# A hybrid attention and SwiGLU block on eight cores: the first and the last two V blocks computed weight by weight, the first loads reordered, the forget logits ahead of the last two V blocks

**Profile.** One profiled execution on the slowest core, in us unless ns is written; L12 is line 12 of the kernel. 1 busy time (PEld: TensorE's weight loads), 2 busy tenths in 40 slices (PEclk: granted clock), 3 DMA queues, 4 the chain that ended last, 5 costly groups with the idle time before them and its releaser, 6 DMA issues.

```text
span 396.5 us, 4846 instructions; the slowest of 8 cores (391.5 to 396.5 us)
## 1 busy us (share of the span) xinstructions
PE 370.5 (93%) x1734; PEld 294.9 (74%) x1734; DVE 307.6 (78%) x353; ACT 248.9 (63%) x356; POOL 74.5 (19%) x68
## 2 busy tenths in 40 slices
PE   5599999999999989999998899998869999999994
PEld 5488878888888668876876687876747888788873
DVE  2657623846777986988789999999968999988993
ACT  1568433745556735654676897774857777677771
POOL 2187400000050761231445100000201000000001
PEclk9699999999999978999999999999969999999998
DMA  6999520740251882544738999999999999999921
GB/s 176 340 332 322 181 80 0 230 143 0 106 160 53 249 257 78 179 141 160 212 108 255 262 224 292 326 332 342 339 299 310 338 338 337 303 327 338 339 108 53
DMA packets 25544, 88.91 MB, mean 224 GB/s; under 512 B 2984, under 2 KB 3240, under 8 KB 25512
## 3 DMA queue, kind: packets, MB, share of 16 engines
q1 hardware_dynamic: 23616, 84.42, 66.4%
q10 hardware_dynamic: 1904, 4.18, 3.9%
HBM read 88.06 MB, written 0.52 MB: 223 GB/s over the span
## 4 chain that ended last, share of the span: by engine, by line
PE 53%; DVE 23%; ACT 9%; issue 7%; DMA 6%; SPq 0%; DVEq 0%; POOLq 0%; ACTq 0%; POOL 0%
DVE w_lo L966 12%; PE acc L1423 7%; PE acc L1417 7%; PE acc L1420 6%; PE acc L386 5%; PE acc L387 5%; PE acc L388 5%; DMA gate_bias<-in_b_branch 3%; ACT w_hi L743 3%; PE turn_ps L1489 3%; DMA raw<-in_weights 3%; PE wide L1400 2%; PE wide L1405 2%; PE wide L1399 2%; ACT fk L828 2%
## 5 line engine op out<-in xcount | busy, mean ns | idle before, releaser
L966 DVE TENSOR_TENSOR w_lo<-raw,w_hi 128x1024 fp32r<-128x1024 f32 x54 | 75.2, 1412 | 10.4 <-ACT w_hi L743 10.1
L966 DVE TENSOR_TENSOR w_lo<-raw_keys,w_hi 128x1024 fp32r<-128x1024 f32 x49 | 65.7, 1366 | 4.6 <-ACT w_hi L743 4.0
L743 ACT ACTIVATE w_hi<-raw 128x1024 fp32r<-128x1024 f32 x56 | 57.4, 1055 | 3.9 <-DMA raw<-in_weights 3.7
L743 ACT ACTIVATE w_hi<-raw_keys 128x1024 fp32r<-128x1024 f32 x50 | 51.2, 1053 | 0.7 <-PE acc L1423 0.6
L386 PE MATMUL acc<-w_hi,xg 128*128 128x512 f32 (+1 forms) x80 | 30.8, 385 | 7.2 <-DVE w_lo L966 7.2
L1237 POOL TENSOR_SCALAR stat<-stat 128x1 f32<-128x1 f32 x3 | 3.0, 989 | 159.7 <-ACT merged L960 91.1
L1296 POOL TENSOR_TENSOR prob<-prob,inv 128x1024 f32<-128x1024 f32 x11 | 20.8, 1893 | 56.1 <-DVE inv L1092 56.1
L387 PE MATMUL acc<-w_lo,xg 128*128 128x512 f32 (+1 forms) x80 | 30.5, 382 | 0.0
L388 PE MATMUL acc<-w_hi,xg 128*128 128x512 f32 (+1 forms) x80 | 30.5, 381 | 0.0
L966 DVE TENSOR_TENSOR w_lo<-raw_heads,w_hi 128x1024 fp32r<-128x1024 f32 x24 | 28.2, 1220 | 1.7 <-ACT w_hi L743 1.3
L1417 PE MATMUL acc<-w_hi,hT_hi 128*128 128x512 f32 x88 | 29.5, 417 | 0.0
(11 more groups left out here) (227 smaller groups left out, 848.1 us busy)
## 6 DMA issues: line engine op xcount, KB each, us to landing
raw<-in_weights SPq DMA_DIRECT2D x56, 512.0 KB, 8.9
raw_keys<-in_weights SPq DMA_DIRECT2D x50, 512.0 KB, 18.5
raw_heads<-in_weights SPq DMA_DIRECT2D x24, 512.0 KB, 19.1
raw_tail<-in_weights SPq DMA_DIRECT2D x10, 512.0 KB, 18.4
raw<-in_x_rows SPq DMA_DIRECT2D x8, 512.0 KB, 13.9
x_in<-in_x_blocks SPq DMA_DIRECT2D x6, 512.0 KB, 14.2
gate_bias<-in_b_branch ACTq DMA_DIRECT2D x6, 256.0 KB, 8.4
x_in<-in_x_blocks SPq DMA_DIRECT2D x4, 256.0 KB, 10.8
```

Of the source, the lines that this page charges most:

```text
L743: act.activation(out, in_, ACT.Copy).then_inc(signal, 1)
L966: dve.tensor_tensor(out, whole, f32(high), ALU.subtract).then_inc(signal, 1)
```

**Old kernel.**

| | before |
|---|---|
| time, median of 3 runs | 403.36 us (397.98 to 430.32) |
| profiled execution, its own time | 398.38 us |
| span of the slowest core in it | 396.5 us (cores 391.5 to 396.5) |
| PE (TensorE) busy | 370.5 us, 93% of the span |
| DVE (VectorE) busy | 307.6 us, 78% |
| ACT (ScalarE) busy | 248.9 us, 63% |
| POOL (GpSimd) busy | 74.5 us, 19% |
| DMA | 88.91 MB, mean 224 GB/s |

**Task.**

```python
def rmsnorm(x, g):
    xf = x.astype(jnp.float32)
    r = lax.rsqrt(jnp.mean(xf * xf, axis=-1, keepdims=True) + EPS)
    return (xf * r).astype(x.dtype) * g
...
def fox_attention(q, k, v, logf):
    ...
    cum = jnp.cumsum(logf, axis=1)
    ...
        sc = jnp.einsum('bqhd,bkhd->bhqk', qi, k).astype(jnp.float32) * scale
        bias = cqi[..., :, None] - cum_k[:, :, None, :]
        ...
        sc = jnp.where(mask[None, None], sc + bias, -jnp.inf)
        p = jax.nn.softmax(sc, axis=-1)
        return jnp.einsum('bhqk,bkhd->bqhd', p.astype(v.dtype), v)
...
def reference(...):
    b, s, _ = x.shape                      # 1, 1024; D_MODEL = 1024
    ...
    for l in range(DEPTH):
        h = rmsnorm(x, g_mix_pre[l])
        z = h @ w_in[l]
        (fq, fk, fv, flog, sq, sk, sv, mq, glog) = jnp.split(z, split_idx, axis=-1)

        logf = jax.nn.log_sigmoid((flog + b_fgate[l]).astype(jnp.float32))
        y_fox = fox_attention(fq..., fk..., fv..., logf) @ w_o_fox[l]
        ...
        y_swa = swa_sink_attention(q_s, k_s, v_s, sinks[l]) @ w_o_swa[l]
        ...
        y_mem = memory_cross_attention(mq..., mem_n, w_mem_kv[l]) @ w_o_mem[l]

        gates = jax.nn.sigmoid(glog + b_branch[l]).reshape(b, s, N_BRANCH, D_MODEL)
        merged = gates[:, :, 0] * y_fox + gates[:, :, 1] * y_swa + gates[:, :, 2] * y_mem
        x = x + rmsnorm(merged @ w_out[l], g_mix_post[l])

        h = rmsnorm(x, g_ffn_pre[l])
        a, c = jnp.split(h @ w_ffn_in[l], 2, axis=-1)
        x = x + rmsnorm((jax.nn.silu(a) * c) @ w_ffn_out[l], g_ffn_post[l])
    return x
```

**Patch.**

- The first two V blocks are computed together: for each weight piece, both blocks take their products with it, each into its own accumulator. The same is done for the last two, where each of the first three pieces is given free as soon as both blocks have used it.
- The order of the first loads and splits is: weight 0, first halves of x blocks 0 and 1, weight 1, second halves of both, weights 2 and 3, x block 2.
- The constants come in two loads: the gains' columns at the start, the rest (and the masks, key rows, bias and sinks) behind the splits of weights 2 and 3. VectorE waits for them later, GpSimd for the rope tables too.
- Both forget logits come ahead of the last two V blocks. The first part of their chain on ScalarE stays with them, and the rest, with all of VectorE's part, comes behind the copies of the last two V blocks and ahead of the queries.
- The warm-up at the start has 23 matmuls instead of 18.

```diff
--- before.py
+++ after.py
@@ -56,7 +56,7 @@
 REFILL_LAG = 1
 MERGE_LAG, FFN_LAG = 2, 2
 EARLY_UNITS = 6
-WARM_UP = (18, 8)
+WARM_UP = (23, 8)
 
 POOL_PIECES = (29, 32, 35)
 ACC = 3
@@ -66,6 +66,8 @@
 GAINS = ("g_mix_post", "g_ffn_pre", "g_ffn_post")
 
 SMALL = dict(ident=(0, 128), rope=(128, 384), sel=(384, 392), g_pre=(392, 400), g_mem=(400, 408))
+
+FACTORS, MATRICES = slice(392, 408), slice(0, 392)
 
 SMALL_EARLY = dict(tri=(0, 128), band=(128, 384), w_flog=(384, 448))
 
@@ -155,52 +157,57 @@
 
 
 
-        self.add("x_scale", 0, 0)
-        self.add("x_scale", 0, 1)
-        self.add("x", 0, 0)
-        self.add("split", self.next_piece())
-        self.add("x", 0, 1)
-        for w in range(3):
+        for part in range(2):
             self.add("split", self.next_piece())
-        for i, part in ((1, 0), (1, 1), (2, 0)):
-            self.add("x_scale", i, part)
-        for i in (1, 2):
-            self.add("x", i, 0)
-            if i == 1:
-                self.add("x", i, 1)
-            self.add("x_norm", i - 1)
-            self.add("x_root", i - 1)
+            for i in range(2):
+                self.add("x_scale", i, part)
+                self.add("x", i, part)
+        for w in range(2):
+            self.add("split", self.next_piece())
+        self.add("constants")
+        self.add("x_scale", 2, 0)
+        self.add("x", 2, 0)
+        for i in range(2):
+            self.add("x_norm", i)
+            self.add("x_root", i)
         self.add("x_scale", 3, 0)
         self.add("x_norm", 2)
         self.add("x_root", 2)
-        for i in range(NB):
+        for i in range(0, NB - 2):
             if i + 4 < NB:
                 self.add("x_scale", i + 4, 0)
             if i == NB - 3:
                 self.add("diag")
-            g = self.group()
-            self.add("v", i, g)
-            self.add("v_keep", i, g)
+            if i == 0:
+                pair = [self.group(), self.group()]
+                self.add("v_pair", 0, *pair)
+            if i >= 2:
+                g = self.group()
+                self.add("v", i, g)
+            self.add("v_keep", i, pair[i] if i < 2 else g)
             if i + 3 < NB:
                 self.add("x", i + 3, 0)
                 self.add("x_norm", i + 3)
                 self.add("x_root", i + 3)
-            if i == NB - 3:
-                for w in range(4, SPLIT_SLOTS):
-                    self.add("split", w)
-                self.rows_of = [self.group(), self.group()]
-                for h in range(2):
-                    self.add("rows", h, self.rows_of[h])
-            if i == NB - 1:
-                for w in range(4):
-                    self.refill(w, lag=0)
-            if i >= NB - 2:
-                h, g = i - (NB - 2), self.group()
-                self.add("flog", h, g)
-                self.add("flog_keep", h, g)
+        for w in range(4, SPLIT_SLOTS):
+            self.add("split", w)
+        self.rows_of = [self.group(), self.group()]
+        for h in range(2):
+            self.add("rows", h, self.rows_of[h])
+        for h in range(2):
+            g = self.group()
+            self.add("flog", h, g)
+            self.add("flog_keep", h, g)
+        self.add("forget")
+        pair = [self.group(), self.group()]
+        self.add("v_pair", NB - 2, *pair)
+        for w in range(4):
+            self.refill(w, lag=0)
+        for i in range(2):
+            self.add("v_keep", NB - 2 + i, pair[i])
+        self.add("forget_bias")
         for piece in self.pieces_of("own", "fq", 4, lambda g, w: [("q_keep", "fq", g, w)]):
             self.put(piece)
-        self.add("forget")
 
         for b in range(4):
             w = self.next_piece()
@@ -537,6 +544,7 @@
     (small_loaded, early_loaded, rows_loaded, sinks_loaded, x_own_loaded, gains_loaded) = (
         sem(n) for n in ("small_loaded", "early_loaded", "rows_loaded", "sinks_loaded", "x_own_loaded", "gains_loaded"))
     x_loaded = [sem(f"x_loaded{n}") for n in range(NB + 2)]
+    factors_loaded = sem("factors_loaded")
     bias_loaded = [sem(f"gate_bias_loaded{n}") for n in range(2)]
     out_stored = sem("out_stored")
     w_hi_ready, w_lo_ready, w_lo_pool, w_used = (sem(n) for n in ("w_hi_ready", "w_lo_ready", "w_lo_pool", "w_used"))
@@ -547,7 +555,7 @@
     mem_squared, mem_meaned, mem_rooted = sem("mem_squared"), sem("mem_meaned"), sem("mem_rooted")
     ready = sem("constants_ready")
     half_set, sink_ready = sem("half_set"), sem("sink_ready")
-    v_done, v_hi_done = sem("v_done"), sem("v_hi_done")
+    v_done, fv_used, v_hi_done = sem("v_done"), sem("fv_used"), sem("v_hi_done")
     diag_ready, rows_done, rows_kept = sem("diag_ready"), sem("rows_done"), sem("rows_kept")
     wf_hi_done, wf_ready = sem("wf_hi_done"), sem("wf_ready")
     flog_done, flog_low, z_scaled = (sem(n) for n in ("flog_done", "flog_low", "z_scaled"))
@@ -591,7 +599,7 @@
 
         if i >= 2:
             return [(i + 3, slice(0, KD))]
-        return [(2 * i + 1 + part, slice(KD // 2 * part, KD // 2 * (part + 1))) for part in range(2)]
+        return [(2 * part + 1 + i, slice(KD // 2 * part, KD // 2 * (part + 1))) for part in range(2)]
 
     def by_pool(w):
 
@@ -619,7 +627,7 @@
 
         name = plan.weights[w]
         if name[0] == "fv":
-            return v_done, NB
+            return (fv_used, name[1] + 1) if name[1] < KD // 2 - 1 else (v_done, NB)
         if name[0] == "fk":
             return k_done, 2 * name[1] + 2
         return w_used, streamed_at[name] + 1
@@ -748,11 +756,7 @@
             act.dma_start(gate_bias[:, n % 2, :], d["b_branch"][0:1, HALF * n:HALF * (n + 1)].to_broadcast([P, HALF]))\
                 .then_inc(bias_loaded[n % 2], 16)
 
-        act.dma_start(small[:], d["small"]).then_inc(small_loaded, 16)
-        act.dma_start(small_early[:], d["small_early"]).then_inc(early_loaded, 16)
-        act.dma_start(key_rows[:], d["key_rows"]).then_inc(rows_loaded, 16)
-        act.dma_start(f_bias[:], d["b_fgate"]).then_inc(rows_loaded, 16)
-        act.dma_start(sink[:], d["sinks"][0:1, :].to_broadcast([P, HEADS])).then_inc(sinks_loaded, 16)
+        act.dma_start(small[:, FACTORS], d["small"][:, FACTORS]).then_inc(factors_loaded, 16)
 
         for kind, *a in steps:
             if kind == "split":
@@ -761,6 +765,12 @@
                 if w >= SPLIT_SLOTS:
                     act.wait_ge(*used(w - SPLIT_SLOTS))
                 copy(hi(w), slot_of(("w", w)), w_hi_ready)
+            elif kind == "constants":
+                act.dma_start(small[:, MATRICES], d["small"][:, MATRICES]).then_inc(small_loaded, 16)
+                act.dma_start(small_early[:], d["small_early"]).then_inc(early_loaded, 16)
+                act.dma_start(key_rows[:], d["key_rows"]).then_inc(rows_loaded, 16)
+                act.dma_start(f_bias[:], d["b_fgate"]).then_inc(rows_loaded, 16)
+                act.dma_start(sink[:], d["sinks"][0:1, :].to_broadcast([P, HEADS])).then_inc(sinks_loaded, 16)
             elif kind == "x":
                 i, part_of = a
                 n, ks = x_parts(i)[part_of]
@@ -806,6 +816,7 @@
                 act.activation(f_low[:], f_low[:], ACT.Exp, scale=-1.0).then_inc(gate_act, 1)
                 act.wait_ge(gate_act, 3)
                 act.activation(f_low[:], f_low[:], ACT.Ln, bias=1.0).then_inc(gate_act, 1)
+            elif kind == "forget_bias":
                 act.wait_ge(gate_dve, 3)
                 act.wait_ge(bias_cleared, 1)
                 copy(key_bias[0:HEADS, :], f_z[:], bias_hi_done)
@@ -973,8 +984,6 @@
 
         dve.memset(f32(wf[:]), 0.0).then_inc(wf_ready, 1)
         dve.memset(f32(key_bias[:]), 0.0).then_inc(bias_cleared, 1)
-        dve.wait_ge(small_loaded, 16)
-
         for kind, *a in steps:
             if kind == "split":
                 w, = a
@@ -1001,6 +1010,7 @@
                 scaled_low(v[:, m, :, 1, :], bank(g).rearrange("p (h d) -> p h d", h=HEADS), rstd[:, m:m + 1],
                            v[:, m, :, 0, :], acc_freed[g % ACC])
             elif kind == "diag":
+                dve.wait_ge(small_loaded, 16)
                 dve.wait_ge(rooted, NB)
                 for m in range(NB):
                     dve.tensor_scalar(diag[:, m // 4, m % 4, :], ident, rstd[:, m:m + 1], None, ALU.mult)\
@@ -1014,7 +1024,7 @@
                 dve.wait_ge(*freed(g))
                 dve.wait_ge(*freed(plan.rows_of[h]))
                 dve.tensor_tensor(f_z[:, cut], f_z[:, cut], rstd_rows[0:HEADS, cut], ALU.mult).then_inc(z_scaled, 1)
-            elif kind == "forget":
+            elif kind == "forget_bias":
 
                 dve.wait_ge(rows_loaded, 32)
                 dve.wait_ge(gate_act, 4)
@@ -1245,7 +1255,7 @@
         low_half, high_half = slice(0, HD // 2), slice(HD // 2, HD)
         pool.memset(minus_half[:], -0.5).then_inc(half_set, 1)
         pool.wait_ge(half_set, 1)
-        pool.wait_ge(small_loaded, 16)
+        pool.wait_ge(factors_loaded, 16)
         for kind, *a in steps:
```

(28 more changed lines are left out.)

**Outcome.** Run time went down by 0.54%.

| | before | after |
|---|---|---|
| time, median | 398.92 us | 396.99 us |
| ratio, 95% interval | 1 | 0.9946 [0.9924, 0.9967] |
| profiled execution, its own time | 398.38 us | 396.8 us |
| span of the slowest core | 396.5 us (cores 391.5 to 396.5) | 395.0 us (cores 390.2 to 395.0) |
| PE busy | 370.5 us, 93% | 369.9 us, 94% |

The change makes the kernel 0.5% faster, about 2 us. The time before, measured with it, was 398.92 us; the 403.36 us ahead of the prediction came from few executions.

A forecast was written before the change was run, and what follows sets the result against it. The prediction took first loads, then TensorE from 14 us, as the bound. Earlier start 3.5 plus kept clock 1.8 made 5.3 us, less 3.1 given back: 398.4 - 2.2 = 396.2 us; forecast 396.0 us, range 392.5 to 401.0.

The forecast's parts named there:

- the start: First loads to fourth V block: 5.3 us gained, about 3.1 us given back, 2.2 us left.
- the late half: Forget logits, their chain and last V blocks: changes little, as TensorE has no idle time of its own, 14 to 110 us.
- The early start: First loads: first weight lands at 7 to 8 us, first product starts near 10.5 us, 3.5 us earlier.
- the pair wouldn't be starved: First two V blocks: each weight feeds twelve products (2.8 us), more than the 1.5 us between arrivals.
- the first products keep the full clock: First nine products: longer warm-up leaves a pause of only 2 us, keeping the clock, worth 9 x 0.2 = 1.8 us.
- The give-back: Fourth x block: TensorE wants its low part at 27.4 us, it comes near 30.5 us; about 3.1 us lost.
- its case of 401 us: Start, strongest way to the other side: constants' small packets delay x blocks by 3 us, clock falls again; about 401 us.
- blamed the bytes: Fourth x block: DMA engines 0.98 to 0.99 busy from 9 to 28 us, the bytes ahead of it the same.
- The later stages pass the gain on: Later stages: released by TensorE's progress, so the 2.2 us gain stays, 398.4 to 396.2 us.

**Why the predicted time held while its account of the gain was wrong.**

The prediction's sum gave 396.2 us, a gain of 2.2 us on the profiled 398.4 us; its forecast was 396.0 us, and the 0.2 us between the two have no term. Measured were 396.99 us against 398.92 us, a gain of 1.9 us (ratio 0.9946 [0.9924, 0.9967]). That the size held is luck: the prediction took the gain from the wrong half of the change, and two misses of about 2 us cancel in the sum, the start (2.2 us forecast, none left) and the late half (nothing forecast, 2.4 us measured).

**The main cause: the key bias is ready ahead of the first key group, so VectorE has no backlog in the key stage.** Before, the forget logits' chain ended behind the queries, and the first key group was evicted from its accumulator at 90.48 us on core 0; after, at 84.55 us. With the backlog VectorE reduced the first scores 5.9 us after they had begun (126.74 to 132.60 us); without it 4.1 us (127.78 to 131.90 us). From the queries to the memory values the time fell from 102.2 to 99.8 us, the median of the cores. With the forget logits, their chain and the last two V blocks changed alone, and the start as before, the ratio was 0.9921 [0.9894, 0.9948] and the stage took 99.8 us. With the whole change but the chain back behind the queries, it was 0.9986 [0.9955, 1.0017], the stage took 101.2 us, and TensorE's waits at the first scores were 0.63 and 1.77 us again.

**Most of that gain comes by way of the clock.** TensorE's waits for the exponentials fell from 0.47 and 1.78 us to one of 0.76 us on core 0, but new ones of 0.79 us (82 us) and 0.78 us (147 us) took their place: 2.25 us of waits in the stage before, 2.32 us after. What went away is the half clock (a granted clock of 0.50) that six of eight cores had for 3.4 to 6.8 us between 129 and 152 us. In all the traces with the chain behind the queries 15 of 24 cores had it in this stage, with the chain ahead of them 6 of 40. The cores with the late chain and no half clock took 98.7 to 102.0 us, median 100.8; those with it 100.8 to 103.2 us, median 102.4. As an estimate from these medians, against 99.8 us with the early chain, the late chain costs 1.0 us by waits where the clock holds and 2.6 us where it falls. That the longer wait makes the clock fall is not shown: on four cores it fell 0.9 to 1.8 us behind it, but core 6 had the same wait and kept the clock.

**The step that failed: "the late half changes little, since the chain that ends in the key bias holds up no product".** That was read from TensorE's idle time up to 110 us, and TensorE was indeed busy all the time, even up to 126 us. VectorE already ran late by then: in the kernel before no key eviction waited for TensorE, after the change the last five did, the last one by 2.18 us. Three accumulators hid this from TensorE during the keys; it was paid for at the first scores, 36 us after the bias. Work that comes late on VectorE pushes all that stands behind it: before, the first scores were complete at 129.2 us, and their maximum began at 132.60 us, when VectorE had worked off, without a pause from 125.0 us on, what stood ahead of it. The Trainium skill, "TensorE: Matmul & The Clock Gate", section "Architectural detail: the array is 16× 32×32, not 1× 128×128", says of ScalarE and VectorE: "ACT/DVE are strict FIFO". The trace agrees, by those 3.4 us.

**The early start: right in kind, too large.** The first product was to start at 10.5 us, 3.5 us earlier. It started at 11.6 us on that core, 2.5 us earlier, and 1.9 us earlier in the median of the cores (12.8 to 10.9 us). The weight no longer sets it: TensorE now waits for the first x half, and then 0.69 us for the third V weight, though the prediction held that the pair wouldn't be starved. That the first products keep the full clock, worth 1.8 us in the sum, was right on four of the eight cores only. The pause was 2.4 us instead of 7.2 us on core 0, and 1.5 to 2.9 us over the eight, but on the other four the granted clock was 0.50 for 3.4 us from 10.9 to 12.2 us on.

**The give-back: right in its place, too small.** The prediction let 3.1 us be lost ahead of the fourth V block and 2.2 us be left. TensorE did wait there, 2.63 us on core 0 and 1.8 to 3.2 us on six of the eight cores. But the x block's low part was to come 1 us earlier, at 30.5 us, and came at 32.5 us on core 0, 0.9 us later than before. Behind the wait the clock fell to 0.50 for 3.4 us on three cores, which the prediction named only for its case of 401 us. So nothing was left in the median: the queries start at 70.0 us before and 70.25 us after. The two cores without the wait began them at 67.9 and 67.2 us. With the new start alone, and the last V blocks and the forget logits as before, the ratio was 0.9987 [0.9959, 1.0014].

**What holds the fourth x block.** The prediction named the square of the third row block ahead of it, and blamed the bytes. The order is what counts: ScalarE stood for 2.98 us at the square's load and then copied the first V block out, while the x block lay scaled from 27.3 us on. With only the x block's high and low parts moved ahead of the square and of that copy, all loads alike, the low part ended at 28.7 us. Of these 3.7 us, 1.1 us are the low part itself, which took 1.23 us and not 2.29 us. The ratio was 0.9906 [0.9869, 0.9943] where the whole change had 0.9953 [0.9926, 0.9979] on the same chip. Why the square's load itself landed later on core 0 (27.47 us against 26.62 us) was not tried; the loads of the constants now lie amid the x blocks, which would fit, and from 14 to 28 us the DMA engines moved 289 to 301 GB/s on the eight cores after, against 327 to 336 GB/s before. The prediction's case for 401 us, the small packets of the constants amid the x blocks, may have a part in it.

**The later stages pass the gain on**: right. From the memory values to the first branch projection it is 80.7 us in every kernel here, the median of the cores.

**What to carry to other kernels.**

An engine that takes over the results of the bottleneck engine and never waits for it in a stage is late there, even if the bottleneck is busy; look for "<-PE" at its evictions and follow the backlog to the first place where buffers no longer hide it. When an early start is won, look for the next item that stands behind a waiting instruction in an engine's own order, and move the item before moving loads. Split a sum by stages that a trace can show, since a right total doesn't show that its terms are right. Within a stage, add up the waits before and after and look at the granted clock beside them: a wait can move without the sum falling, and the gain can lie in the clock. Look at every core, too: here one core kept its clock where the next one lost it.

**What the runs showed of the hardware.**

A slower VectorE beside GpSimd. The low part of the fourth x block (128x1024, fp32), begun at 30.18 us on core 0 while GpSimd scaled the next x block (29.50 to 31.40 us), took 2.29 us. Before the change it overlapped such a scaling too and took 2.30 us. In the kernel that moved it no scaling ran beside it, and it took 1.23 us.

A clock between the two levels. On the two chips of the experiments most cores were granted 0.81 for about 100 us near the end. In one execution, that of the kernel with the new start alone, core 1 and core 2 from 296 to 390 us:

```profile
296.00:390.00 94.00, 93.24 (x402) 74.81 (x402) 83.26 (x86) 71.33 (x90) 1.81 (x3) 0.97 0.90 305
```

```profile
296.00:390.00 94.00, 94.00 (x370) 78.08 (x369) 76.13 (x78) 63.55 (x79) 0.55 (x1) 0.81 0.79 261
```

The one fits 402 matmuls into the stretch, the other 370. Core 1 had half clock up to 301 us and full clock from there. Both had been busy with matmuls since 11 us. The Trainium skill, "TensorE: Matmul & The Clock Gate", section "Seeing it yourself", tells of a peak-current limiter that takes a die to 13/16 of the clock, 0.8125, once three of its cores run dense matmuls. The level agrees with the trace's records, 0.8125. That the whole die follows doesn't show here: cores 2, 3, 6 and 7 had it in that execution, and 0, 1, 4 and 5 did not. Why these executions show it, and the two profiled ones of the first comparison don't, is open.
